# Memory projections as filler in the state space part and four norm gaps; the convolution moved from TensorE to VectorE, ScalarE and GpSimd

## The chip, the cores and the metric

The kernel runs on one core of a Trainium2 chip. The metric is device time in microseconds (us) of one execution. PE is TensorE, DVE is VectorE, ACT is ScalarE, POOL is GpSimd, SP the sync engine, whose queue loads the weights.

## What is computed

Two transformer blocks for 512 tokens of width 1024, all in f32. The first has two layers; each is a mixer, a cross attention to 256 memory rows and a squared-relu MLP, with a layer norm (m, a, f, numbered 0 and 1) after each. The mixer of layer 0 has a long causal depthwise convolution and a state space branch (SSD); the mixer of layer 1 is gated linear attention. The parts that the change touches:

```
def causal_depthwise_conv(x, w, b): ...                # width 31, one filter for each channel
def even_mixer(...):
    conv_val, conv_gate, z, xbc, dt = split(x @ w_in)
    u = causal_depthwise_conv(conv_val * sigmoid(conv_gate), conv_w, conv_b)
    u = silu(layer_norm(u, conv_ln_g, conv_ln_b))
    xs, bm, cm = split(silu(causal_depthwise_conv(xbc, ssm_conv_w, ssm_conv_b)))
    y = ssd_chunked(xs * dt, dt * a, bm, cm)            # 4 chunks of 128 tokens, 16 heads, state 128
    y = rms_norm((y + xs * d_skip) * silu(z), ssm_norm_g)
    return concatenate([u, y]) @ w_out
def memory_cross_attention(x, mem, w_q, w_k, w_v, w_o):
    q, k, v = x @ w_q, mem @ w_k, mem @ w_v            # k and v depend on mem alone
    ...
h = layer_norm(ALPHA * h + m, ...)                     # three times in each layer
```

The second block (three attention branches, gates, an output product) is not touched.

## The kernel before, in words

Each large product is made exact enough by splitting: an operand is `hi` (rounded to f32r) and `lo` (the rest), and `product3` (L546) issues three matmuls: hi hi, hi lo, lo hi (L548 to L550). The weights come in panels of 1 MB in the order of `PLAN` (L46): SP loads panel n into one of two `raw` slots, ACT writes its `w_hi` halves (`split_chunk`, L1205, L1203), DVE its `w_lo` halves (L1849, L1845), in four slots. PE goes through the same plan. A panel of kind FM gives two chunks of 128 channels by 512 tokens; FM_MEM the same with the 256 memory columns; TM two chunks of token rows; TM_MEM one. Chunks go to four PSUM banks, and PE waits until the bank's last chunk was read. Small products use four other banks in the order of `aux_plan` (L132). Every engine runs one instruction stream, written out by hand; semaphores order them, and an engine that waits holds back all that is behind it.

Start: x is transposed, then `xbc`, `conv_in` (eight panels, value and gate in turn) and `z`. ACT writes the sigmoid of a gate chunk (L1389), DVE multiplies (L2084) into `U`, ACT writes silu of z into h (L1395).

The convolution of width 31 has eight channel groups. Five (`DVE_CONV`) are done by DVE, two at a time, with 31 instructions a group: one `tensor_scalar` (L2102), thirty `scalar_tensor_tensor` (L2107), which read U and the running sum. Between taps DVE does `side_work`: a product into U or a split. Three groups (`PE_CONV`) are done by PE with diagonal matrices that POOL writes into three slots (L494, ident times the tap's weight) and a matmul that accumulates the tap (`convolve`, L774, two PE instructions a tap, 93 taps). 42 taps stand after `z`; the other 51 are spread over the eight waits of the state space part.

State space part, for each of four token tiles c: PE writes C B products, transposes xs and B (L804, L672); ACT copies xs and B (L1412, L1414); DVE multiplies XDT (L2161), XW (L2163) and M (L2167), then the skip (L2172); PE makes the outputs and the state (L827, L831, L834); DVE adds and gates (L2180, L2195); ACT squares and makes the rms factor (L1418 to L1423); DVE makes the next tile's `differences` (L2138 to L2142), ACT its `decays` (L1403 to L1405); DVE scales y, PE transposes it, ACT writes x_hi (L1429) and DVE x_lo (L2222). Then `even_out_ssm`, the norm of the convolution, `even_out_conv`.

Norm gaps. A row norm needs the last residual rows, ACT's factor, DVE's scaled rows (L1976), PE's transposes (`turn_rows`, `turn_rest`, L672) and the scaled columns with their hi and lo (L1991, L1300, L1872) before the next product can start. After the mixers (m0, m1) the memory is loaded, transposed (`turned_memory`) and split into y (`memory_operand`), and the four key panels `xk` and four value panels `xv` run there. In the gaps a0 and f0 (and a1) there is nothing but the norm; the first four chunks of the next stage are interleaved (`wide`). POOL applies the gains to the residual rows (`full_rows`, L505, L506).

Of the kernel before, what the change touches and what calls it, by code (L numbers as in the profile page):

```python
# [7 lines left out]
ALU = mybir.AluOpType  # L8
# [33 lines left out]
def weight_plan():  # L42
# [15 lines left out]
    add("z", "even_w_in", 0, range(2 * D, 3 * D, PANEL), TM)  # L58
    rows("even_out_ssm", "even_w_out", D)
    rows("even_out_conv", "even_w_out", 0)  # L60

    def attention(i):
        add(f"xk{i}", f"xa_w_k{i}", 0, range(0, D, PANEL), FM_MEM)
        add(f"xv{i}", f"xa_w_v{i}", 0, range(0, D, PANEL), TM_MEM)
        add(f"xq{i}", f"xa_w_q{i}", 0, range(0, D, PANEL), FM)
        rows(f"xo{i}", f"xa_w_o{i}", 0)
# [5 lines left out]

    attention(0)
    mlp(0)
    add("gla_qk", "odd_w_in", 0, range(0, D, PANEL), FM)
# [3 lines left out]
    rows("odd_out", "odd_w_out", 0)  # L79
    attention(1)  # L80
# [51 lines left out]
def aux_plan():  # L132

    e = [("x", k) for k in range(KC)] + [("par", i) for i in range(4)] + [("dt_rows",), ("dt",)]
    e += [("acs", 0)] + [("bc", 0, q) for q in range(4)]
# [7 lines left out]
    e += [("ln", "conv", i) for i in range(2)] + [("mem", 0, j) for j in range(4)]  # L143
# [31 lines left out]
    e += [("mem", 1, j) for j in range(4)] + ln("m1") + attention(1) + ln("a1")  # L175
# [55 lines left out]
FIRST_TAPS = 42  # L231
PE_TAPS = -(-(PE_CONV * CONV_W - FIRST_TAPS) // (2 * TT))


def build(nc, w, out):

    with ExitStack() as ctx:
# [5 lines left out]
        def sem(name):  # L243
# [32 lines left out]
        h_spill = nc.dram_tensor("h_spill", [P, KC * T], F32, kind="Internal").ap()  # L276

# [16 lines left out]
                 "diag_ready tap_done h_ready ln_hi hid_relu unit_max unit_exp p_ready log_ready b_ready eb_ready qkt_ready  "  # L294
# [40 lines left out]
        mem_in = area(10240, 2, D)  # L335
# [2313 lines left out]
```

## Time and profile before

| what | value |
|---|---|
| median of 3 runs | 2594.59 us (2591.99 to 2596.28) |
| the profiled execution | 2590.02 us |
| its span, first to last instruction | 2588.3 us |
| busy: PE, DVE, ACT, POOL | 2413.6 (93% of the span), 1307.3, 885.1, 218.3 us |
| mean granted clock of PE | 0.973 of full speed |

The span is the profiled execution's own; times of day in the rows below count from its start. Busy time of an engine is no measure of what it is worth: it counts only where the others wait for it.

### The profile page before, as it was taken

How to read it: one execution, taken by the hardware profiler on the slowest of the kernel's cores; microseconds unless marked ns; L12 is line 12 of the kernel's file. 1: busy time of each engine (PE TensorE's matmuls, PEld its weight loads, DVE VectorE, ACT ScalarE, POOL GpSimd, SP SyncE). 2: the span in 40 equal slices, each digit the busy share in tenths (PEclk: the TensorE clock that was granted, in tenths of full speed). 3: DMA queues.
4: the chain of work that ended last, by engine and by line, in shares of the span. 5: the costliest groups of instructions: out<-in, count | busy, mean ns of one | idle time of the engine just before them, and what ended most of it. 6: DMA issues, size and time to landing. Idle time of an engine off the chain costs nothing.

```text
span 2588.3 us, 29595 instructions
## 1 busy us (share of the span) xinstructions
PE 2413.6 (93%) x12162; PEld 1970.3 (76%) x12162; DVE 1307.3 (51%) x1960; ACT 885.1 (34%) x1542; POOL 218.3 (8%) x188
## 2 busy tenths in 40 slices
PE   6998988898999999999899899999989899999988
PEld 5877556796788888788788578888778688778666
DVE  4588667562573333735455384333543725523544
ACT  3421124343233223335333332332334615423343
POOL 0002530040040000300004030000000000000000
PEclk9999999999999999999899999999989999999999
DMA  4321002242233332221233123223322222132112
GB/s 132 101 83 48 17 1 98 98 147 65 65 99 107 94 108 95 76 75 50 82 114 130 45 73 127 94 88 98 98 98 82 66 65 66 49 98 66 33 33 106
DMA packets 175452, 211.69 MB, mean 82 GB/s; under 512 B 16251, under 2 KB 142662, under 8 KB 175062
## 3 DMA queue, kind: packets, MB, share of 16 engines
q1 hardware_dynamic: 166480, 191.90, 23.5%
q10 hardware_dynamic: 8838, 17.90, 1.9%
q8 instruction: 97, 1.59, 0.3%
q14 instruction: 37, 0.30, 0.0%
HBM read 205.59 MB, written 4.19 MB: 81 GB/s over the span
## 4 chain that ended last, share of the span: by engine, by line
PE 84%; DVE 8%; ACT 3%; issue 2%; POOL 1%; ACTq 1%; DVEq 0%
PE gemm L548 24%; PE gemm L549 23%; PE gemm L550 23%; PE gemm L774 2%; PE aux L672 2%; POOL work L494 1%; PE aux L889 1%; DVE w_lo L1849 1%; PE aux L870 1%; PE aux L1139 1%; PE aux L1161 1%; DVE work L2107 1%; PE aux L1152 1%; PE aux L827 1%; ACT w_hi L1205 0%
## 5 line engine op out<-in xcount | busy, mean ns | idle before, releaser
L1849 DVE TENSOR_TENSOR w_lo<-raw,w_hi 128x1024 fp32r<-128x1024 f32 x250 | 321.1, 1312 | 446.6 <-ACT w_hi L1205 446.4
L548 PE MATMUL gemm<-x_hi,w_hi 128*128 128x512 f32 x1288 | 516.3, 401 | 12.1 <-DVE w_lo L1849 7.2
L550 PE MATMUL gemm<-x_hi,w_lo 128*128 128x512 f32 x1288 | 505.2, 392 | 0.0
L549 PE MATMUL gemm<-x_lo,w_hi 128*128 128x512 f32 x1288 | 504.9, 392 | 0.0
L1205 ACT ACTIVATE w_hi<-raw 128x1024 fp32r<-128x1024 f32 x250 | 254.1, 1050 | 264.4 <-PE gemm L550 264.2
L548 PE MATMUL gemm<-w_hi,x_hi 128*128 128x256 f32 (+2 forms) x992 | 314.8, 317 | 6.5 <-DVE x_lo L1872 4.5
L548 PEld LDWEIGHTS gemm<-x_hi,w_hi 128*128 128x128 f32 x1288 | 243.6, 189 | 89.4 <-issue 27.4
L549 PE MATMUL gemm<-w_lo,x_hi 128*128 128x256 f32 (+2 forms) x992 | 309.6, 312 | 0.0
L550 PE MATMUL gemm<-w_hi,x_lo 128*128 128x256 f32 (+2 forms) x992 | 309.5, 312 | 0.0
L548 PE MATMUL gemm<-w_hi,y_hi 128*128 128x512 f32 (+1 forms) x768 | 289.3, 377 | 11.1 <-DVE w_lo L1845 6.2
L549 PE MATMUL gemm<-w_lo,y_hi 128*128 128x512 f32 (+1 forms) x768 | 288.1, 375 | 0.0
L550 PE MATMUL gemm<-w_hi,y_lo 128*128 128x512 f32 (+1 forms) x768 | 288.1, 375 | 0.0
L550 PEld LDWEIGHTS gemm<-x_hi,w_lo 128*128 128x128 f32 x1288 | 243.5, 189 | 52.0
L549 PEld LDWEIGHTS gemm<-x_lo,w_hi 128*128 128x128 f32 x1288 | 244.0, 189 | 47.2
L1845 DVE TENSOR_TENSOR w_lo<-raw,w_hi 128x1024 fp32r<-128x1024 f32 x112 | 134.7, 1223 | 175.7 <-ACT w_hi L1203 171.9
L548 PEld LDWEIGHTS gemm<-w_hi,x_hi 128*128 128x128 f32 x992 | 190.5, 192 | 23.7 <-issue 7.2
L549 PEld LDWEIGHTS gemm<-w_lo,x_hi 128*128 128x128 f32 x992 | 190.6, 192 | 11.1 <-issue 0.7
L550 PEld LDWEIGHTS gemm<-w_hi,x_lo 128*128 128x128 f32 x992 | 190.5, 192 | 10.5
L1203 ACT ACTIVATE w_hi<-raw 128x1024 fp32r<-128x1024 f32 x112 | 115.4, 1054 | 235.7 <-PE gemm L550 226.5
L548 PEld LDWEIGHTS gemm<-w_hi,y_hi 128*128 128x128 f32 x768 | 147.3, 192 | 37.7 <-DVE w_lo L1845 6.6
L549 PEld LDWEIGHTS gemm<-w_lo,y_hi 128*128 128x128 f32 x768 | 147.1, 192 | 25.3
L550 PEld LDWEIGHTS gemm<-w_hi,y_lo 128*128 128x128 f32 x768 | 146.9, 191 | 25.2
(306 smaller groups left out, 2894.6 us busy)
## 6 DMA issues: line engine op xcount, KB each, us to landing
raw<-in_mlp_w_dram SPq DMA_DIRECT2D x64, 1024.0 KB, 5.4
raw<-in_w_in_dram SPq DMA_DIRECT2D x31, 1024.0 KB, 5.3
raw<-in_even_w_in_dram SPq DMA_DIRECT2D x18, 1024.0 KB, 5.3
raw<-in_odd_w_in_dram SPq DMA_DIRECT2D x12, 1024.0 KB, 5.3
raw<-in_even_w_out_dram SPq DMA_DIRECT2D x8, 1024.0 KB, 5.1
raw<-in_xa_w_k_dram SPq DMA_DIRECT2D x8, 1024.0 KB, 5.0
raw<-in_xa_w_v_dram SPq DMA_DIRECT2D x8, 1024.0 KB, 5.1
raw<-in_xa_w_q_dram SPq DMA_DIRECT2D x8, 1024.0 KB, 5.1
```

The lines of the kernel that those rows point to most:

```text
L494: pool.tensor_scalar(DIAG[:, n % 3, :], ident[:, :], par_col("even_conv_w", i * KC + f), None, ALU.mult)\
L548: pe.matmul(dst, a_hi, b_hi, start=first, stop=False)
L549: pe.matmul(dst, a_hi, b_lo, start=False, stop=False)
L550: return pe.matmul(dst, a_lo, b_hi, start=False, stop=last)
L672: return pe.transpose(dst, src, ident[0:src.shape[0], 0:src.shape[0]])
L774: ins = pe.matmul(at["conv"][:, :], DIAG[:, n % 3, :], U[:, f, i:i + T], start=(i == 0), stop=(i == CONV_W - 1))
L827: ins = pe.matmul(dst[:, 64 * j:64 * j + 64], M[:, 8 * g + j, :], XDT[:, 8 * g + j, :], start=True, stop=True)
L870: ins = pe.matmul(dst[:, hh * MEM:(hh + 1) * MEM], XQ[:, k, t * P:(t + 1) * P], KT[:, k, :], start=(d == 0), stop=(d == 1))
L1203: act.activation(piece(w_hi, s), raw_piece(n, s % 2), ACT.Copy).then_inc(w_hi_ready, 1)
L1205: act.activation(w_hi[:, s % W_SLOTS, :, :], raw[:, n % RAW_SLOTS, :, (s % 2) * P:(s % 2 + 1) * P], ACT.Copy).then_inc(w_hi_ready, 1)
L1845: dve.tensor_tensor(piece(w_lo, s), raw_piece(s // 2, s % 2), piece(w_hi, s).bitcast(F32), ALU.subtract).then_inc(w_lo_ready, 1)
L1849: dve.tensor_tensor(w_lo[:, s % W_SLOTS, :, :], raw[:, s // 2 % RAW_SLOTS, :, half], w_hi[:, s % W_SLOTS, :, :].bitcast(F32), ALU.subtract)\
```

## The change

The keys and values of layer 0 (`xk0`, `xv0`, eight panels) are computed in the eight waits of the state space part, and are spilled to DRAM and loaded again ahead of the attention. Those of layer 1 are computed two panels at a time in the gaps m0 (`xk1a`), a0 (`xk1b`), f0 (`xv1a`) and m1 (`xv1b`), spilled likewise. The memory is loaded and transposed once, at the start; its operand lies in y, is spilled by a DMA on POOL's queue and loaded before three of the gaps' groups. The convolution has no PE part: DVE does groups 0, 1, 6, 7; for the pairs (2, 3) and (4, 5) ACT multiplies a tap for both groups (two instructions of 128x512) and POOL adds it to the sum (one instruction of 128x1024, 30 for each pair), with two tap buffers. The taps stand between ACT's other work by fixed counts. `memory_rows(g)` on ACT reads the chunks of memory panel g out of PSUM into x and y, issues the spill, and then splits panel g + 2 of the list. SBUF for this is taken from y, x and h. Some stages' first chunks are ordered by chunk instead of by column, and DVE's row norms of m0 and m1 follow their rows (`lagging`).

```diff
 def weight_plan():
     add("z", ...)
+    add("xk0", "xa_w_k0", 0, range(0, D, PANEL), FM_MEM)
+    add("xv0", "xa_w_v0", 0, range(0, D, PANEL), TM_MEM)
     rows("even_out_ssm", "even_w_out", D)
...
+    add("xk1a", "xa_w_k1", 0, [0, PANEL], FM_MEM)
     attention(0)
+    add("xk1b", "xa_w_k1", 0, [2 * PANEL, 3 * PANEL], FM_MEM)
     mlp(0)
+    add("xv1a", "xa_w_v1", 0, [0, PANEL], TM_MEM)
...
+    add("xv1b", "xa_w_v1", 0, [2 * PANEL, 3 * PANEL], TM_MEM)
     attention(1)
...
-PE_CONV = 3
-DVE_CONV = KC - PE_CONV
+POOL_CONV = ((2, 3), (4, 5))
+DVE_CONV = ((0, 1), (6, 7))
...
@@ POOL @@
-            for n in range(PE_CONV * CONV_W):
-                f, i = DVE_CONV + n // CONV_W, n % CONV_W
-                if n >= 3:
-                    wait_tap(pool, n - 3)
-                pool.tensor_scalar(DIAG[:, n % 3, :], ident[:, :], par_col("even_conv_w", i * KC + f), None, ALU.mult)\
-                    .then_inc(S["diag_ready"], 1)
+            aux_read(pool, "mem", 3)
+            pool.dma_start(mem_spill, y_mem).then_inc(S["mem_spilled"], 16)
+            for p, (f, _) in enumerate(POOL_CONV):
+                for i in range(1, CONV_W):
+                    n = (CONV_W - 1) * p + i - 1
+                    pool.wait_ge(S["taps_ready"], CONV_W * p + i + 1)
+                    pool.tensor_tensor(U[:, f:f + 2, CONV_W - 1:] if i == CONV_W - 1 else CONV_SUM, CONV_SUM,
+                                       CONV_TAP[:, n % 2], ALU.add).then_inc(S["tap_added"], 1)
+                    pool.wait_ge(S["tap_added"], n + 1)
...
+            pool.wait_ge(S["mem_spilled"], 16)
+            pool.wait_ge(S["reloaded"], 16)
+            load_memo()
+            full_rows(0)
+            wait_aux(pool, ("xpv", 0, KC - 1))
+            load_memo()
...
+            wait_aux(pool, ("gt", GH - 1, 1))
+            load_memo()
@@ PE @@
+            def filled_norm(name, src, stage, loads):
+                pe.wait_ge(S["memo_loaded"], 16 * loads)
+                gemm(stage, MEMO_HI, MEMO_LO, panels=1)
+                turn_rows(name, src)
+                gemm(stage, MEMO_HI, MEMO_LO, panels=1)
...
+            def memory_products(g):
+                gemm("xk0" if g < 4 else "xv0", MEM_HI, MEM_LO, panels=1)
+            gemm("xbc", x_hi, x_lo, panels=1)
+            turned_memory()
+            gemm("xbc", x_hi, x_lo, panels=2)
+            gemm("conv_in", x_hi, x_lo, panels=2)
             running_sums(0)
+            gemm("conv_in", x_hi, x_lo, panels=6)
+            gemm("z", x_hi, x_lo, panels=3)
             sums_as_rows(0)
+            gemm("z", x_hi, x_lo, panels=1)
...
-                convolve(at["tap"] + PE_TAPS)
+                memory_products(2 * c)
                 pe.wait_ge(S["m_ready"], c + 1)
...
-                convolve(at["tap"] + PE_TAPS)
+                memory_products(2 * c + 1)
                 pe.wait_ge(S["y_gated"], c + 1)
...
             def cross_attention(i):
-                gemm(f"xk{i}", y_hi, y_lo, ready=lambda k: aux_read(pe, "mem", i, k // 2))
-                turn_rows(f"m{i}", h)
-                gemm(f"xv{i}", y_hi, y_lo, panels=2)
-                turn_rest(f"m{i}", h)
-                gemm(f"xv{i}", y_hi, y_lo, panels=2)
-                gemm(f"xq{i}", x_hi, x_lo, ready=lambda k: column_ready(f"m{i}", k))
+                filled_norm(f"m{i}", h, ("xk1a", "xv1b")[i], (1, 3)[i])
+                gemm(f"xq{i}", x_hi, x_lo, wide="chunks", **row_fill(f"m{i}", h))
+                pe.wait_ge(S["kv_loaded"], 48 * (i + 1))
...
@@ ACT @@
+            def conv_taps(count):
+                for _ in range(count):
+                    n = at["tap"]
+                    if n == len(POOL_CONV) * CONV_W:
+                        return
+                    p, i = n // CONV_W, n % CONV_W
+                    m = (CONV_W - 1) * p + i - 1
...
+                        if p:
+                            act.wait_ge(S["tap_added"], (CONV_W - 1) * p)
+                    elif m >= 2:
+                        act.wait_ge(S["tap_added"], m - 1)
+                    for c in range(2):
...
+                            ins = act.activation(CONV_TAP[:, m % 2, c, :], src, ACT.Identity, scale=scale)
+                    ins.then_inc(S["taps_ready"], 1)
             for f in range(KC):
                 split_to(FIRST_PANEL["conv_in"] + f + 2)
...
                 free_chunk(act.activation(SG[:, f % 2, :], bank[:, :], ACT.Sigmoid), c)
+                conv_taps((0, 0, 0, 0, 2, 4, 4, 4)[f])
             for n in range(4):
                 split_to(FIRST_PANEL["z"] + n + 1)
                 for t2 in range(2):
...
+                    conv_taps(3)
+            split_to(FIRST_PANEL["xk0"] + 1)
...
             for c in range(TT):
...
                 free_aux(act.activation(BT...), ("bt", c))
+                conv_taps(3)
                 act.wait_ge(S["gated"], c + 1)
...
+                memory_rows(2 * c)
+                conv_taps(4)
                 if c + 1 < TT:
                     decays(c + 1)
...
                     ins.then_inc(x_hi_done, 1)
+                conv_taps(4)
+                memory_rows(2 * c + 1)
 # memory_rows(g): evacuates panel g's chunks into x and y, issues the spill, then split_to(FIRST_PANEL["xk0"] + g + 2)
@@ DVE @@
-            for f0 in range(0, DVE_CONV, 2):
+            for part, fs in enumerate(DVE_CONV):
...
             differences(0)
+            split_to(FIRST_PANEL["xk0"] + 1)
             for c in range(TT):
...
                 ins.then_inc(S["y_gated"], 1)
+                split_to(FIRST_PANEL["xk0"] + 2 * c + 2)
+                if c == 3:
+                    dve.wait_ge(S["v_out"], 48)
...
+                split_to(FIRST_PANEL["xk0"] + 2 * c + 3)
...
+            def filled_columns(name, fill, follow):
+                split_to(FIRST_PANEL[fill] + 1)
+                for half in range(2):
+                    split_to(follow + half)
+                    columns(name, range(4 * half, 4 * half + 4))
+            residual_moments("even_out_conv", **lagging("m0"))
+            filled_columns("m0", "xk1a", FIRST_PANEL["xq0"])
```

## Rows read from the trace of the kernel before

**Rows 1.** The page's part 4 (the chain of waits that ended last), by engine.

```profile
PE 84%; DVE 8%; ACT 3%; issue 2%; POOL 1%; ACTq 1%; DVEq 0%
```

**Rows 2.** Stretches: us, busy PE, PEld, DVE, ACT, POOL (instructions), PEclk, DMA share, GB/s.

```profile
159.00:237.00 78.00, 76.55 (x516) 70.53 (x515) 65.81 (x94) 20.25 (x26) 0.00 (x0) 1.00 0.25 82
...
237.00:285.00 48.00, 39.17 (x94) 17.30 (x94) 36.67 (x48) 1.07 (x1) 36.91 (x42) 0.89 0.07 22
...
285.00:411.00 126.00, 102.91 (x474) 63.46 (x472) 83.48 (x192) 30.54 (x81) 44.89 (x48) 0.96 0.01 1
...
511.10:569.10 58.00, 53.48 (x434) 52.91 (x433) 43.66 (x46) 28.68 (x47) 15.12 (x9) 0.97 0.40 128
...
702.70:719.80 17.10, 14.13 (x69) 11.14 (x68) 14.43 (x20) 6.47 (x11) 0.00 (x0) 0.90 0.20 61
...
515.00:538.30 23.30, 23.27 (x194) 23.30 (x195) 12.88 (x14) 11.03 (x23) 0.00 (x0) 1.00 0.46 144
...
539.80:551.80 12.00, 12.00 (x101) 11.85 (x100) 10.16 (x12) 5.85 (x8) 0.00 (x0) 1.00 0.37 117
```

**Rows 3.** The chain that ended last, in order of time: start, us, what.

```profile
237.10 9.87 POOL work L494
...
1146.74 2.37 DVE w_lo L1849 x2
```

**Rows 4.** Single lines: duration in ns, min/median/max; first and last start.

```profile
L1849 DVE TENSOR_TENSOR w_lo<-raw,w_hi x10: 1217/1222/1226, 164.8 to 218.5; 128x1024 fp32r<-128x1024 f32 x10
...
L505 POOL TENSOR_TENSOR h<-h,work x40: 1282/1735/2286, 553.7 to 1553.4; 128x512 f32<-128x512 f32 x40
...
L1533 ACT ACTIVATE work<-work x64: 630/632/634, 726.2 to 1829.4; 128x512 f32<-128x512 f32 x64
...
L1203 ACT ACTIVATE w_hi<-raw x112: 1039/1059/1105, 225.2 to 2561.5; 128x1024 fp32r<-128x1024 f32 x112
```

**Rows 5.** The timeline of DVE: start, us, line, operation, count.

```profile
235.55 10.68 DVE L2107 SCALAR_TENSOR_TENSOR work<-work,par 128x512 f32<-128x512 f32 x16
...
246.26 0.55 DVE L2102 TENSOR_SCALAR work<-work,par 128x512 f32<-128x512 f32 x1
...
285.14 0.16 DVE L2138 TENSOR_TENSOR sm<-aux,sm 128x4 f32<-128x4 f32 x1 [0.88 <-PE aux L791]
```

**Rows 6.** The timelines of DVE (first row) and POOL (second row) at 565.

```profile
564.96 4.53 DVE L1849 TENSOR_TENSOR w_lo<-raw,w_hi 128x1024 fp32r<-128x1024 f32 x2
...
566.25 2.15 POOL L506 TENSOR_TENSOR h<-h,work 128x512 f32<-128x512 f32 x1
```

**Rows 7.** The timeline of ACT; in brackets idle time before, and its releaser.

```profile
160.94 0.60 ACT L1389 ACTIVATE work<-gemm 128x512 f32<-128x512 f32 x1 [4.32 <-PE gemm L550]
...
290.01 0.23 ACT L1403 ACTIVATE sm<-sm 128x32 f32<-128x32 f32 x1 [51.93 <-DVEq L2146]
...
292.05 1.06 ACT L1412 ACTIVATE work<-aux 128x512 f32<-128x512 f32 x2
...
311.20 0.23 ACT L1403 ACTIVATE sm<-sm 128x32 f32<-128x32 f32 x1 [4.18 <-DVEq L2146]
...
316.30 0.64 ACT L1412 ACTIVATE work<-aux 128x512 f32<-128x512 f32 x1
...
349.16 0.65 ACT L1412 ACTIVATE work<-aux 128x512 f32<-128x512 f32 x1
...
383.68 0.65 ACT L1412 ACTIVATE work<-aux 128x512 f32<-128x512 f32 x1
```

**Rows 8.** The timeline of PE.

```profile
511.05 1.91 PE L672 MATMUL aux<-ident,work 128*128 128x128 f32 x16
```

**Rows 9.** Stretches, one line alone: L2107 (DVE busy), then L774 (PE, PEld busy).

```profile
163.50:189.40 25.90, 17.82 (x27) 1.00 0.26 82
...
285.00:411.00 126.00, 48.14 (x102) 17.81 (x102) 0.96 0.01 1
```

**Rows 10.** DMA issues: count, KB each, median us to landing.

```profile
h<-h_spill ACTq DMA_DIRECT2D x1, 2048.0 KB, 8.0
```

More of the change, by code:

```diff
@@ L524, in _ @@
         def _(pe):
-            at = dict(panel=0, chunk=0, aux=0, tap=0, conv=None, gate=0, dst=None)
+            at = dict(panel=0, chunk=0, aux=0, gate=0, dst=None)
             def next_chunk():
@@ L1178, in _ @@
         def _(act):
-            at = dict(step=0, split=0, gate=0, ln=0, sq=0)
+            at = dict(step=0, split=0, gate=0, ln=0, sq=0, tap=0)
             def step(ins):
@@ new lines, in stage_keys @@
+            def stage_keys(stage, half):
+                c = stage_chunk(stage) + 2 * half
+                if stage == "xk1b" and half == 0:
+                    act.wait_ge(S["k_out"], 32)
+                for s in range(2):
+                    bank = wait_chunk(act, c + s)
+                    free_chunk(act.activation(STAGE[:, (2 * half + s) * MEM:(2 * half + s + 1) * MEM], bank[:, 0:MEM],
+                                              ACT.Copy), c + s)
+                if half:
+                    for n in range(4):
+                        chunk_read(act, stage_chunk(stage) + n)
+                    act.dma_start(k_spill[1][:, 0:D] if stage == "xk1a" else k_spill[1][:, D:2 * D], STAGE)\
+                       .then_inc(S["k_out"], 16)
@@ new lines, in last_values, with load_values @@
+            def last_values(half):
+                c = stage_chunk("xv1b") + half
+                bank = wait_chunk(act, c)
+                free_chunk(act.activation(VM[:, :, 512 + half * PANEL:512 + (half + 1) * PANEL],
+                                          bank[:, :].rearrange("p (t n) -> p t n", t=2), ACT.Copy), c)
+            def load_values(i, panels):
+                cols = slice(0, panels * PANEL)
+                for t in range(2):
+                    act.dma_start(VM[:, t, cols].rearrange("p (n c) -> p n c", c=PANEL),
+                                  v_spill[i][:, 0:panels * 2 * PANEL].rearrange("p (n t c) -> p t n c", t=2, c=PANEL)[:, t])\
+                       .then_inc(S["kv_loaded"], 16)
@@ L2292, in mlp @@
                         residual_moments(st, 28, **lagging("f0"))
-                        columns("f0", range(KC), beside=lambda k: split_to(at["split"] // 2) if k == 0 else None)
+                        filled_columns("f0", "xv1a", FIRST_PANEL["gla_qk"])
                     else:
```

315 lines of the change are left out of this document (176 added, 139 removed).

## The prediction

> **What bounds the kernel now.** First the busy times and the chain of waits: PE is busy 93% of the span and holds 84% of the chain that ended last, so time goes only where PE's own work or a wait of PE goes [rows 1]. Then the table by stretch, for the places that the change touches [rows 2]. From 159 to 237 (second half of `conv_in`, `z`) PE works 76.55 of 78 us. From 237 to 285 it runs convolution taps only, 39.17 of 48 us, at a granted clock of 0.89. From 285 to 411 (state space part) it is busy 102.91 of 126 us, 51 of the 93 taps among them. Then the norm gaps: m0 takes 58.0 us, nearly all of it the eight memory panels, which are more than the norm needs to hide (m1 has the same panels); a0, with nothing but the norm, takes 17.1, of which PE works 14.13 (f0 is like it). The chain shows who paced the taps at 237: POOL, where one diagonal matrix took 9.87 us [rows 3]. The rows of single lines give the prices [rows 4].
>
> **The change, step by step**, against the profiled execution's 2590.0 us (1.7 us more than its span, 4.6 us under the median of the runs, 2594.59).
>
> *1. Conv_in, z and the taps, up to DVE's first `differences`.* Before, they start at 285.1 [rows 5]. Removed from PE: 93 taps of two matmuls each, and DVE's fifth channel. Added: 60 POOL additions of 128x1024, each fed by two ACT products. With nothing in the way DVE's four channels would end where the pair loop ends before, at 246.2 [rows 5], plus a few us; but DVE and POOL do not run beside each other. Where both have two SBUF inputs, two `w_lo` take 4.53 us beside POOL and 2.37 us alone, and a POOL addition takes 2.15 us where one alone takes 1.28 [rows 3, 4, 6]: they alternate. The 2.16 us that POOL added to the pair is the port time of two 512-column additions, so of one of 1024 columns; doubling the free one gives 2.56. Bounds 2.16 to 2.56; I take 2.3, between the ends and on the side of the blocked row, since here too POOL nearly always finds DVE at work.
>
> ACT's first tap follows the sigmoid of f=4 at 161.5 [rows 7]; the 16 memory transposes, now ahead of it, are 1.91 us of PE [rows 8]. Two taps are four products of 0.63 us [rows 4]: the first addition at 166.0. By the counts, 38 taps (14 in `conv_in`, 24 in `z`) lie ahead of the state space part, that is 36 additions: 82.8 us. DVE still has 27 tap instructions of its first pair [rows 9] and 60 of its second, at 0.667 us in a row (16 in 10.68 [rows 5]): 58.0; and 10 `w_lo` [rows 4] at 1.19: 11.9. POOL stands still for two taps (2.5 us) between its pairs, since the second base waits for 30 additions. Sum 166.0 + 82.8 + 58.0 + 11.9 + 2.5 = 321.2, against 285.1: **+36**. ACT is in order: while it waits for an addition, the splits and the evacuations of `z` wait behind it, and then PE, so POOL's lateness cannot stay POOL's own. High end, with 2.56: +45. Low end: only 31 additions must come before ACT leaves `z` and the differences run beside the rest: 166.0 + 67.0 + 58.0 + 11.9 + 2.5 = 305.4, then four `w_hi` of 1.06, so ACT's `decays` at 309.6 against 290.0 [rows 7]: +20.
>
> Here a rule is weighed. The rows show that DVE's stream of paired taps kept POOL's small instruction out for 9.87 us, until a single-input instruction came at 246.26 [rows 3, 5]. The Trainium skill, SBUF — State Buffer, "Who interferes with whom", says that whichever of the two engines starts first holds the shared pair of ports for its whole instruction and the other is fully blocked. By that rule the two take turns and step 1 is +36; by the row DVE goes first and step 1 is nearer to +20. The total of port time is the same by both, and I keep +36.
>
> *2. The four tiles of the state space part.* I count from one first XS copy to the next: 24.3, 32.9 and 34.5 us before, then 27.3 to the start of `even_out_ssm` at 411.0 [rows 7, 2]. PE's filler changes from 13 taps to two memory panels, 2 x 5.83 us (23.3 us for four [rows 2]). Added to ACT in a tile: four chunk evacuations, four `w_hi`, and 3 + 4 + 4 taps (tiles 0 and 1; two in tile 2). (a) Three additions fall between DVE's XDT, XW and M products, which all read two SBUF inputs: 6.9 us. (b) Ahead of `decays` ACT waited 4.2 us for DVE [rows 7]; now 0.8 + 2.1 us of evacuation and splits, two taps at once (2.5) and two at POOL's pace (4.6) stand there, 10.0: +5.8. (c) Between x_hi and the next XS copy, 2.0 us before [rows 7], stand four taps (7.1) and 2.9 us of evacuation and splits: +10.0. Tile 0: +22.7. Tile 1: the same, less 5.8, since there PE's filler set part of the 32.9: +16.9. Tile 2: two additions and 2.9 us of splits against the 5.8: +2. Tile 3: 0; its wait for three value spills is about as long as the relief of PE. Together **+42**. Low end, port time alone: 22 additions x 2.16, 14 DVE instructions of 1.22 [rows 4] and 8 `w_lo` make 74.1 us for tiles 0 and 1 against 57.1: +17. High end +48.
>
> *3. The norm gaps.* m0: two panels (11.65) and 32 transposes (3.8) for 58.0: -42.5; m1 with its value panels (12.0 [rows 2]): -42.2. a0 and f0 gain two panels each, 11.65 and 12.0, and lose their idle time, 17.1 - 14.13 = 3.0 [rows 2]: +8.7 and +9.0. POOL's `full_rows` runs beside DVE's splits as before; 1.3 us each for m0 and m1. Sum **-64**. The splits of the first fill panel are done ahead, so PE starts it at once, and the norm's last row and columns are covered by the second panel and by the first chunks of the stage that follows. Bounds -70 (the first matmuls of a0 and f0, held up by their operands, give back 1.7 us more each) to -58.
>
> *4. Moves at no cost.* The memory operand is spilled once and loaded three times on POOL's queue, keys and values are spilled and loaded on ACT's. A transfer of 2048 KB lands in 8.0 us [rows 10], and each load has more than 40 us of `even_out`, `xo` or `odd_out` before its first reader. Without that cover it would cost PE about 10 us at each gap. The ACT waits for spills stand behind longer work. The weight loads, which share the DMA engines, fill 0.46 of them at most in these stretches [rows 2].
>
> **Sum**: 36 + 42 - 64 = +14, so 2604 on the profiled execution's base and **2608 us** on the median's. Ends: 20 + 17 - 70 = -33 (2562) and 45 + 48 - 58 = +35 (2630).
>
> **Rivals.** *A, POOL runs beside DVE (2515 us).* For it: the additions are one engine's own work and PE's 101 us of taps and POOL waits really go. Against: the alternation in [rows 6]. Then ACT leaves `z` at 166.0 + 31 x 2.56 + 2.5 = 247.9, decays come at 252.1 (-38); the tiles lose (b) and (c) but not (a): +16, +10, -3; with -64 that is -79. *B, serial but mostly hidden (2567 us).* DVE's stream goes first, as in [rows 3], and in the tiles POOL works while ACT and PE do the rest: 20 + 17 - 64 = -27. It decides as soon as ACT's taps find their buffer free. *C, PE's clock (2635 us).* PE idles far more now from 166 to 321 and in the tiles; with 9 us idle of 48 it was already granted 0.89 [rows 2]. The tiles hold 102.9 - 48.1 = 54.8 us of PE work besides taps [rows 2, 9], most of it on their chain; at 1.2 instead of 2.4 GHz for half of it that is +27 on the forecast. It decides when the granted clock of the tiles falls under about 0.8. *D, the memory operand comes late (2638 us)*: its loads wait behind POOL's other work, 10 us at each of the three. By a rule of the Trainium skill (SBUF — State Buffer, "SBUF: two separate sides") a DMA issued from GpSimd needs it to write the descriptors, and DVE can lock it out; no run here shows a DMA on POOL's queue.
>
> **How the numbers follow.** Forecast 0.48, A 0.13, B 0.22, C 0.12, D 0.05. The forecast's own range, 2590 to 2630, is nearly all slower by over 0.2% (5 us, what a measurement of this kernel can tell from no change), a tenth of all within it. Faster: A, B and a little of the forecast, 0.36; same 0.11; slower 0.53. The range leaves out A and the far side of C and D: 2555 to 2645.
>
> **What would show it.** Step 1: POOL additions of 2.2 to 3.5 us from 166 on, DVE tap instructions beside them spread to 2 us and more, ACT idle ahead of its tap products "until POOL", the first `differences` at 315 to 330. Step 2: XS copies 45 to 50 us apart in tiles 0 and 1. Step 3: m0 and m1 gaps near 16 us, no PE wait there on a DMA. Wrong if POOL's additions run at 2.5 us with DVE's taps still 0.67 us apart (A), if the differences come before 300 (B), or if PE waits for `memo` (D).

## The result, and the profile after

The changed kernel takes 2614.54 us (median of 4 runs, 2611.80 to 2616.34) against 2594.43 us (4 runs): the ratio is 1.0081, 95% interval 1.0068 to 1.0094. It is slower by 20.1 us; forecast were +14 and a time of 2608. The profiled execution takes 2611.80 us, its span is 2609.7 us, 21.4 us over that of before, and the steps below are read from it.

The page's part 1 (PE's and DVE's, ACT's and POOL's busy time) and the first line of its chain, after:

```profile
PE 2349.8 (90%) x11960; PEld 1953.6 (75%) x11960; DVE 1354.5 (52%) x1925; ACT 959.5 (37%) x1659; POOL 321.0 (12%) x159
...
PE 78%; DVE 10%; ACT 5%; POOL 4%; issue 2%; ACTq 1%; DVEq 0%; POOLq 0%
```

PE works 64 us less than before, and the time rises all the same: PE's share of the chain falls from 84% [rows 1] to 78%, and POOL, DVE and ACT take it over. The span can be cut at two marks, ACT's first decay exponential and PE's first matmul of `even_out_ssm`:

| stretch | before | after | difference | forecast |
|---|---|---|---|---|
| start to ACT's first decays | 290.01 | 325.67 | +35.7 | +36 |
| decays to `even_out_ssm` (four tiles) | 120.99 | 166.85 | +45.9 | +42 |
| `even_out_ssm` to the end | 2177.3 | 2117.2 | -60.1 | -64 |
| span | 2588.3 | 2609.7 | +21.4 | +14 |

**Start to decays.** The timelines of DVE, POOL and ACT show it (start, us, engine, line, operation, count; in brackets the idle time before it and what ended it):

```profile
171.31 2.92 POOL L515 TENSOR_TENSOR y_plain<-y_plain 128x1024 f32<-128x1024 f32 x1 [69.06 <-ACT y_plain L1479]
...
175.24 6.96 DVE L2243 SCALAR_TENSOR_TENSOR y_plain<-work,par,y_plain 128x512 f32<-128x512 f32 x4
...
205.90 55.51 POOL L515 TENSOR_TENSOR y_plain<-y_plain 128x1024 f32<-128x1024 f32 x20 [18.21 <-ACT y_plain L1479]
...
240.83 1.22 DVE L1981 TENSOR_TENSOR w_lo<-raw,w_hi 128x1024 fp32r<-128x1024 f32 x1 [16.98 <-ACT w_hi L1236]
...
272.44 36.99 DVE L2243 SCALAR_TENSOR_TENSOR y_plain<-work,par,y_plain 128x512 f32<-128x512 f32 x46
...
285.77 27.18 POOL L515 TENSOR_TENSOR y_plain<-y_plain 128x1024 f32<-128x1024 f32 x1 [5.38 <-ACT y_plain L1479]
...
310.79 0.16 DVE L2267 TENSOR_TENSOR sm<-aux,sm 128x4 f32<-128x4 f32 x1
...
312.99 1.33 ACT L1479 ACTIVATE y_plain<-work,par 128x512 f32<-128x512 f32 x2 [26.14 <-POOL y_plain L515]
...
325.67 0.23 ACT L1540 ACTIVATE sm<-sm 128x32 f32<-128x32 f32 x1
```

The table by stretch (columns as in [rows 2]) for the same time and then for the four tiles, each from one first XS copy to the next:

```profile
171.30:321.10 149.80, 84.03 (x536) 77.16 (x534) 127.23 (x128) 64.16 (x94) 117.32 (x34) 0.76 0.11 36
...
327.71:370.89 43.18, 27.40 (x188) 24.97 (x188) 36.67 (x50) 26.01 (x52) 28.63 (x11) 0.82 0.16 50
...
370.89:426.41 55.52, 35.30 (x192) 29.46 (x192) 41.16 (x55) 26.14 (x52) 30.21 (x12) 0.72 0.14 46
...
426.41:465.81 39.40, 30.83 (x204) 27.94 (x205) 31.52 (x55) 14.80 (x31) 5.81 (x3) 0.86 0.26 82
...
465.81:492.52 26.71, 21.77 (x135) 18.30 (x134) 19.81 (x26) 8.21 (x22) 0.00 (x0) 0.87 0.16 51
```

A group of four taps takes DVE 6.96 us beside POOL, where 16 in a row took 10.68 [rows 5], and POOL's additions of 1024 columns take 55.5 us for twenty. In the first stretch, from POOL's first addition to the end of the 34th, DVE's and POOL's records together cover 145.9 of 149.8 us (starts and ends of all of them merged): hardly a moment has neither at work, and what the two would take one after the other fills the stretch. That is the serial sum of step 1. One part looks different from what I had drawn: at 285.77 one addition takes 27.18 us, because DVE's last 46 taps run through first, and ACT stands still behind it for 26.14 us.

**The tiles** last 43.2, 55.5, 39.4 and 26.7 us; before 24.3, 32.9, 34.5 and 27.3 [rows 7, 2]. The timeline of DVE in tile 1 shows the additions between its products (an instruction of 1024 columns takes 1.2 us alone [rows 4]):

```profile
374.63 2.94 DVE L2290 TENSOR_TENSOR work<-work,sm 128x1024 f32<-128x1024 f32 x1
...
377.61 3.29 DVE L2292 TENSOR_TENSOR work<-work,sm 128x1024 f32<-128x1024 f32 x1
...
380.81 4.54 DVE L2296 TENSOR_TENSOR work<-work 128x1024 f32<-128x1024 f32 x2
```

**The norm gaps** lose what was forecast but for a wait that is the same in all four (timeline of PE, at m0, a0, f0 and m1; then the chain of waits that leads to the first of them):

```profile
606.20 0.30 PE L705 MATMUL aux<-ident,h 128*128 128x128 f32 x1 [2.29 <-ACT work L1363]
...
756.50 0.63 PE L705 MATMUL aux<-ident,h 128*128 128x128 f32 x4 [2.28 <-ACT work L1363]
...
1125.06 0.41 PE L705 MATMUL aux<-ident,h 128*128 128x128 f32 x2 [2.49 <-ACT work L1377]
...
1398.97 0.30 PE L705 MATMUL aux<-ident,h 128*128 128x128 f32 x1 [2.43 <-ACT work L1387]
```

```profile
596.74 1.06 ACT w_hi L1236
...
597.82 2.36 DVE w_lo L1981 x2
...
600.18 1.44 DVE work L2123 x2
...
604.77 0.63 ACT x_hi L1331
...
605.40 0.56 ACT work L1363 x2
...
606.20 0.63 PE aux L705 x4
```

The second panel gives PE 6 us of cover; the chain by the splits, the scaled columns, x_hi and the evacuation of the keys takes 9.5 us from 596.7.

**The start** holds a term that I had not listed. ACT's timeline, after:

```profile
3.26 0.47 ACTq L1400 DMA_DIRECT2D y_plain<-in_mem_dram  x1
...
8.81 1.65 ACTq L1413 DMA_DIRECT2D work<-in_even_conv_w_dram  x2
...
10.49 2.54 ACTq L1415 DMA_DIRECT2D w_small<-in_even_w_in_dram  x1
...
19.39 1.06 ACT L1236 ACTIVATE w_hi<-raw 128x1024 fp32r<-128x1024 f32 x1
```

The memory's load is now issued ahead of nineteen small DMAs, and late ones of these take longer to issue (1.65 and 2.54 us; what they take without it stands with e11_late_memory). ACT gets to its first weight halves at 19.39, and PE's first large product runs from 31.05 to 71.10 instead of 27.62 to 66.12.

### The profile page after: what moved, and what is told of

It reads as the page before. It is cut to its first block, busy times and chain, and to the rows that moved or that the text cites. A ratio compares the mean times of both kernels' runs of the same rounds, so it can differ in the third digit from the quotient of the medians.

```text
span 2609.7 us, 29328 instructions
## 1 busy us (share of the span) xinstructions
PE 2349.8 (90%) x11960; PEld 1953.6 (75%) x11960; DVE 1354.5 (52%) x1925; ACT 959.5 (37%) x1659; POOL 321.0 (12%) x159
## 4 chain that ended last, share of the span: by engine, by line
PE 78%; DVE 10%; ACT 5%; POOL 4%; issue 2%; ACTq 1%; DVEq 0%; POOLq 0%
PE gemm L578 23%; PE gemm L579 22%; PE gemm L580 22%; POOL y_plain L515 4%; PE aux L705 2%; DVE w_lo L1981 2%; PE aux L917 1%; DVE y_plain L2243 1%; ACT w_hi L1236 1%; PE aux L898 1%; PE aux L1170 1%; PE aux L859 1%; PE aux L1192 1%; DVE work L2296 1%; ACT y_plain L1479 1%
## 5 line engine op out<-in xcount | busy, mean ns | idle before, releaser
L1981 DVE TENSOR_TENSOR w_lo<-raw,w_hi 128x1024 fp32r<-128x1024 f32 x250 | 342.0, 1397 | 447.2 <-ACT w_hi L1236 447.0
L578 PE MATMUL gemm<-w_hi,y_hi 128*128 128x512 f32 (+1 forms) x704 | 270.6, 384 | 6.3 <-DVE w_lo L1977 6.3
L579 PE MATMUL gemm<-w_lo,y_hi 128*128 128x512 f32 (+1 forms) x704 | 269.5, 383 | 0.0
L580 PE MATMUL gemm<-w_hi,y_lo 128*128 128x512 f32 x640 | 250.6, 392 | 0.0
L578 PEld LDWEIGHTS gemm<-w_hi,x_hi 128*128 128x128 f32 x992 | 192.2, 194 | 45.9 <-DVE w_lo L1981 17.6
L1977 DVE TENSOR_TENSOR w_lo<-raw,w_hi 128x1024 fp32r<-128x1024 f32 x112 | 134.6, 1221 | 172.2 <-ACT w_hi L1234 168.6
L579 PEld LDWEIGHTS gemm<-w_lo,x_hi 128*128 128x128 f32 x992 | 192.4, 194 | 10.9 <-issue 0.7
L515 POOL TENSOR_TENSOR y_plain<-y_plain 128x1024 f32<-128x1024 f32 x58 | 182.4, 3145 | 144.0 <-ACT y_plain L1479 140.4
L578 PEld LDWEIGHTS gemm<-w_hi,y_hi 128*128 128x128 f32 x704 | 134.6, 191 | 32.2 <-DVE w_lo L1977 6.7
L579 PEld LDWEIGHTS gemm<-w_lo,y_hi 128*128 128x128 f32 x704 | 134.3, 191 | 25.4 <-issue 0.2
```

The lines of the kernel that those rows point to most:

```text
L515: pool.tensor_tensor(U[:, f:f + 2, CONV_W - 1:] if i == CONV_W - 1 else CONV_SUM, CONV_SUM, CONV_TAP[:, n % 2], ALU.add).then_inc(S["tap_a ...
L578: pe.matmul(dst, a_hi, b_hi, start=first, stop=False)
L579: pe.matmul(dst, a_hi, b_lo, start=False, stop=False)
L580: return pe.matmul(dst, a_lo, b_hi, start=False, stop=last)
L1977: dve.tensor_tensor(piece(w_lo, s), raw_piece(s // 2, s % 2), piece(w_hi, s).bitcast(F32), ALU.subtract).then_inc(w_lo_ready, 1)
L1981: dve.tensor_tensor(w_lo[:, s % W_SLOTS, :, :], raw[:, s // 2 % RAW_SLOTS, :, half], w_hi[:, s % W_SLOTS, :, :].bitcast(F32), ALU.subtract)\
```

## The experiments

All times in us. "Decays" is the start of ACT's first decay exponential, "tiles" the time from there to `even_out_ssm`, "rest" what follows to the end of the span; these three are of the profiled execution, "time" is the median of the runs. Times without an interval are single runs.

| kernel | decays | tiles | rest | time | ratio (95%) |
|---|---|---|---|---|---|
| before | 290.0 | 121.0 | 2177.3 | 2594.4 | |
| changed | 325.7 | 166.9 | 2117.2 | 2614.5 | 1.0081 (1.0068 to 1.0094) |
| e1_short_adds | 269.5 | 140.2 | 2119.8 | 2531.6 | |
| e2_dve_all | 339.9 | 129.8 | 2123.5 | 2593.4 | 0.9997 (0.9987 to 1.0007) |
| e3_pe2_act | 298.8 | 128.4 | 2123.6 | 2552.4 | 0.9842 (0.9827 to 0.9856) |
| e4_pe2_pool | 302.9 | 129.6 | 2123.5 | 2558.5 | 0.9865 (0.9845 to 0.9884) |
| e5_short_taps | 279.8 | 167.7 | 2117.1 | 2566.7 | |
| e6_short_products | 321.1 | 164.6 | 2124.1 | 2608.8 | 1.0063 (1.0039 to 1.0086) |
| e7_warm | 326.3 | 173.4 | 2121.0 | 2621.6 | 1.0111 (1.0096 to 1.0126) |
| e8_bubble | 329.4 | 167.4 | 2117.2 | 2618.0 | 1.0099 (1.0082 to 1.0116) |
| e9_both_short | 271.8 | 132.3 | 2117.1 | 2523.3 | |
| e10_both_short_bubble | 265.7 | 135.1 | 2117.8 | 2520.3 | |
| e11_late_memory | 320.8 | 166.9 | 2117.1 | 2609.5 | 1.0057 (1.0043 to 1.0071) |
| e12_pe2_late_memory | 295.8 | 128.5 | 2123.7 | 2550.5 | 0.9828 (0.9815 to 0.9841) |

The rest, the same code in all but the first row except for what ACT waits for in a norm, comes out between 2117 and 2124: 7 us is what its comparison between kernels leaves open.

The theory that the expectations call the port theory is that of the prediction: DVE and POOL share something that only one of the two can use at a time. What the traces show of it is that the two alternate and that their times add up.

**e1_short_adds: POOL's part made small.**

```diff
-pool.tensor_tensor(... CONV_SUM, CONV_SUM, CONV_TAP[:, n % 2], ALU.add)
+pool.tensor_tensor((...)[:, :, 0:8], CONV_SUM[:, :, 0:8], CONV_TAP[:, n % 2, :, 0:8], ALU.add)
```

> The changed kernel, but each of POOL's 60 additions covers 8 of the 512 columns (the rest of four convolution channels is left out); ACT's products, their places and all waits stay. Port theory (DVE and POOL cannot run beside each other, so POOL's additions and DVE's taps add up): POOL takes next to nothing, DVE's taps go back to 0.667 us, ACT's decays of the first tile come near 252 instead of 325.7, the tiles lose most of their 46 us, and the time falls to 2500 to 2530. Rival (ACT's queue: it is the products themselves and their place between splits and evacuations that hold up DVE and PE): the time stays at 2590 or above, with ACT's decays after 300. Rival (PE's clock makes the tiles long): decays near 252, but the tiles stay within 10 us of 167.

Decays 56 us earlier, tiles 26.7 us shorter, 2531.6 us: the port theory, not ACT's queue; the clock has at most a part in the tiles (rival C). The decays come later than the expected 252, though, and the time is 1.6 us above the range. The timeline of POOL shows one reason: an addition of 16 elements a partition that lasts 18.96 us, with ACT behind it. It explains some 4 us: the decays come 8.8 us behind DVE's first differences (260.73), before the change 4.9. Why the differences themselves came later than that expectation allows is open.

```profile
241.82 18.96 POOL L515 TENSOR_TENSOR y_plain<-y_plain 128x16 f32<-128x16 f32 x1 [7.55 <-ACT y_plain L1479]
```

**e5_short_taps: the mirror, DVE's part made small.**

```diff
-ins = dve.scalar_tensor_tensor(... else acc, U[:, f, i:i + T], ..., acc, ALU.mult, ALU.add)
+ins = dve.scalar_tensor_tensor((... else acc)[:, 0:8], U[:, f, i:i + 8], ..., acc[:, 0:8], ALU.mult, ALU.add)
```

> The changed kernel, but DVE's fused taps (60 of each pair) cover 8 of the 512 columns, so most of the other four convolution channels is left out; POOL's additions and ACT's products are whole. Port theory, the mirror of e1_short_adds: POOL's additions run at their free 2.4 us, 36 of them and its waits bring ACT's decays to 262 to 275 instead of 325.7; the tiles keep their 167 (no convolution tap of DVE lies there): 2550 to 2565. Rival (ACT's queue: products and their places): decays stay after 310, 2600 or above.

Decays at 279.8, tiles 167.7, 2566.7 us. The sizes are some 5 and 2 us above what was expected, the theory holds: with the other side's taps gone, the same additions run mostly at 2.4 us (24 of them in 64.88) and ACT's queue, unchanged, is through 46 us earlier. The tiles, where no fused tap lies, don't move.

```profile
167.91 2.40 POOL L515 TENSOR_TENSOR y_plain<-y_plain 128x1024 f32<-128x1024 f32 x1 [67.33 <-ACT y_plain L1479]
...
191.85 64.88 POOL L515 TENSOR_TENSOR y_plain<-y_plain 128x1024 f32<-128x1024 f32 x24 [9.10 <-ACT y_plain L1479]
```

**e6_short_products: ACT's part made small.**

```diff
-act.activation(CONV_TAP[:, m % 2, c, :], src, ACT.Identity, scale=scale)
+act.activation(CONV_TAP[:, m % 2, c, 0:8], src[:, 0:8], ACT.Identity, scale=scale)
...
-pool.tensor_tensor(..., CONV_SUM, CONV_TAP[:, n % 2], ALU.add)
+pool.tensor_tensor(..., CONV_SUM, U[:, f:f + 2, i:i + T], ALU.add)
```

> The changed kernel, but ACT's products (all but the first of each pair) cover 8 of 512 columns and POOL adds the unscaled inputs instead, at full size: four channels get wrong weights, ACT loses about 100 of its 120 products' time, POOL and DVE do all that they did. Port theory: the port stays full, decays within 8 us of 325.7, the tiles give back at most 10 us of their 46: 2598 to 2615. Rival (ACT's queue): ACT's 1.3 us a tap are the pace, decays 20 us earlier or more, 2590 or below.

Decays 4.6 us earlier, tiles 2.3 us shorter, 2608.8 us, as the port theory has it. While the port is full, ACT's products cost next to nothing.

**e2_dve_all: no helper at all.**

```diff
-POOL_CONV = ((2, 3), (4, 5))
-DVE_CONV = ((0, 1), (6, 7))
+POOL_CONV = ()
+DVE_CONV = ((0, 1), (2, 3), (4, 5), (6, 7))
```

> The changed kernel, but DVE convolves all eight channels in four pairs; no ACT products, no POOL additions. Port theory: a tap of two channels costs DVE 1.33 us, while the addition that it replaces held the port for over 2.2, so although DVE now does all of it before the first differences (near 330, decays near 335, +9 against the changed kernel) the tiles lose their POOL waits (-36 to -40): 2575 to 2600, faster than the changed kernel. Rival (POOL is a true helper, its work lies beside DVE's): 62 tap pairs more on DVE's stream, +83 at the decays, less the tiles: 2640 or more.

2593.4 us, 21 us faster than the changed kernel, inside the range of the port theory. DVE convolves all eight channels alone and gives ACT its decays only 14 us later than with two helpers; the tiles get back 37 of their 46 us.

**e9_both_short: ACT's products made small too.**

With the edit of e1_short_adds:

```diff
-act.activation(CONV_TAP[:, m % 2, c, :], src, ACT.Identity, scale=scale)
+act.activation(CONV_TAP[:, m % 2, c, 0:8], src[:, 0:8], ACT.Identity, scale=scale)
```

> The changed kernel with both halves of the tap small: ACT's products and POOL's additions cover 8 of 512 columns (four convolution channels left out); order, waits and memory panels stay. It tells what is left of e1_short_adds (decays 269.8, tiles 139.9 us) when ACT's products go too. If the products cost ACT's queue what the traces suggest (DVE idle 18 us for w_hi halves that stand behind products; ten products' time in each of two tiles): decays near 252 to 260, tiles 128 to 133 as in e2_dve_all, which has neither, 2502 to 2515. If products cost nothing: decays 265 to 270, tiles 137 or more, 2525 or above.

The tiles answer as expected, 132.3 us; so of their +45.9 us some 27 go with POOL's additions (166.9 to 140.2; PE's slower clock goes with them, see rival C), 8 with ACT's products (140.2 to 132.3), and 11 are left, of which e2_dve_all, with neither, still has 8.8: the memory panels with their evacuations and splits. The decays do not answer, 271.8, 2 us later than in e1_short_adds, and so the time, 2523.3, lies between the two expectations. A POOL addition of 0.22 us was kept out for 27.12 us this time, and ACT with it:

```profile
232.79 27.12 POOL L515 TENSOR_TENSOR y_plain<-y_plain 128x16 f32<-128x16 f32 x1 [3.37 <-ACT y_plain L1479]
...
260.32 1.52 ACT L1476 ACTIVATE y_plain<-work,par 128x512 f32<-128x512 f32 x2 [27.29 <-POOL work L515]
```

**e8_bubble and e10_both_short_bubble: seven gaps in DVE's stream.** Both have this edit, the one on the changed kernel, the other on e9_both_short.

```diff
                         added[f] = at["step"]
+                    if part == 1 and i % 4 == 0 and 0 < i < CONV_W - 1:
+                        dve.wait_ge(dve_step, at["step"])
                     if i % 2 == 0:
                         side_work()
```

> The changed kernel, but in the second pair DVE waits, after every fourth tap index, for its own last tap: seven gaps of about 0.1 us in a stream that has none and that kept one POOL addition out for 27.2 us. Port theory: POOL gets in at a gap, the 27 us go, DVE ends its taps later by as much, ACT's decays stay within 5 us of 325.7 and the time within 5 us of 2614.5. Rival (the addition that was kept out is the loss: ACT stood still for 26 us behind it): decays and time 15 to 26 us earlier.

> e9_both_short with e8_bubble's seven waits of DVE for its own last tap in the second pair. In e9_both_short one POOL addition of 0.22 us was kept out for 27.1 us; ACT stood behind it until DVE's taps had ended, and its decays came 12.1 us after DVE's first differences (before the change 5.1). Where the port is not full, what is kept out should cost: without the seven waits' 1 us, the decays come 5 us after the differences, near 265 instead of 272.0, and the time 5 to 8 us lower. If ACT's other work sets the 12 us, nothing changes.

```profile
273.05 50.16 DVE L2243 SCALAR_TENSOR_TENSOR y_plain<-work,par,y_plain 128x512 f32<-128x512 f32 x46
...
286.38 16.56 POOL L515 TENSOR_TENSOR y_plain<-y_plain 128x1024 f32<-128x1024 f32 x6 [5.39 <-ACT y_plain L1479]
```

```profile
232.98 0.80 POOL L515 TENSOR_TENSOR y_plain<-y_plain 128x16 f32<-128x16 f32 x1 [3.30 <-ACT y_plain L1479]
...
265.72 0.23 ACT L1540 ACTIVATE sm<-sm 128x32 f32<-128x32 f32 x1 [13.27 <-DVEq L2277]
```

In e8_bubble the long addition is gone: six additions in 16.56 us, and DVE's 46 taps take 50.16 us instead of 36.99 (see 272.44 above). Decays +3.8 us, time +3.5 us: the 27 us were no loss, only an order. POOL did not come in at one of the gaps, though: its addition arrived 7 taps after one, at 286.38, and was let in at the next tap, 3.4 us ahead of the next gap. In e6_short_products, without gaps, an addition that arrived after 7 taps was let in as well, so that the gaps did it fits the count in the last section and is not shown. In e10_both_short_bubble, where the port has room, the decays come 4.9 us after the first differences (260.86) instead of 11.9, 6 us earlier, as expected; the time falls by 3.0 us, less than the expected 5 to 8, because the tiles took 2.8 us longer, and why is open. Both are single runs, and runs of the changed kernel differ by up to 4.5 us; the 6 us stand in the traces.

**e3_pe2_act and e4_pe2_pool: the convolution without additions on POOL.** The memory panels stay in the tiles and gaps; PE gets two channels, all 62 taps behind `z`, DVE six.

```diff
-POOL_CONV = ((2, 3), (4, 5))
-DVE_CONV = ((0, 1), (6, 7))
+POOL_CONV = ()
+DVE_CONV = ((0, 1), (2, 3), (4, 5))
+PE_CONV = (6, 7)
...
             gemm("z", x_hi, x_lo, panels=1)
             aux_read(pe, "mem", 3)
+            convolve(PE_TAPS)
...
+# e3_pe2_act, on ACT:
+    act.activation(DIAG[:, n % 8, :], ident[:, :], ACT.Identity, scale=par_col("even_conv_w", i * KC + f))
+# e4_pe2_pool, on POOL:
+    pool.tensor_scalar(DIAG[:, n % 8, :], ident[:, :], par_col("even_conv_w", i * KC + f), None, ALU.mult)
```

> The changed kernel with its memory panels where they are, but the convolution without POOL: DVE has six channels in three pairs, PE two (62 taps of two matmuls, all behind z), and ACT, idle there, writes the diagonal matrices into eight slots. Port theory: DVE's stream ends near 288, PE's taps (0.86 us each) near 292, decays near 294 (+4 against the kernel before), the tiles within 8 us of before, the norm gaps keep their -60: 2530 to 2555. Rival (the memory panels in the tiles cost the 46 us there, not POOL): the tiles stay at 150 us or more and the time comes to 2575 or above.

> As e3_pe2_act, but POOL writes the diagonal matrices (0.6 us each), as in the kernel before, with eight slots instead of three. If a stream of paired DVE taps keeps POOL out until DVE does something else (as at 237 in the kernel before and at 285 in the changed one): PE gets eight taps ahead, then waits for DVE's stream to end near 288, and does the other taps behind it: decays near 335, 2575 to 2590. If the two engines take turns, instruction by instruction: POOL's 0.6 us fits between taps, DVE ends some 20 to 35 us later at most, PE's taps are not held up by more than that: 2540 to 2565.

```profile
252.45 38.51 DVE L2290 SCALAR_TENSOR_TENSOR y_plain<-work,par,y_plain 128x512 f32<-128x512 f32 x58
...
291.37 0.40 ACT L1534 ACTIVATE y_plain<-ident,par 128x128 f32<-128x128 f32 x1 [0.46 <-PE gemm L829]
...
298.24 0.69 ACT L1589 ACTIVATE work<-gemm,par 128x512 f32<-128x512 f32 x1 [5.89 <-PE gemm L829]
```

```profile
245.62 6.29 POOL L532 TENSOR_SCALAR y_plain<-ident,par 128x128 f32<-128x128 f32 x1 [137.40 <-PE gemm L831]
...
251.90 41.78 POOL L532 TENSOR_SCALAR y_plain<-ident,par 128x128 f32<-128x128 f32 x53
...
252.15 44.48 DVE L2283 SCALAR_TENSOR_TENSOR y_plain<-work,par,y_plain 128x512 f32<-128x512 f32 x58
```

e3_pe2_act takes 2552.4 us, 1.6% less than before: the tiles come to 128.4 us with all eight memory panels in them, so the panels were never what made them long. DVE's last 58 taps in one run take 0.66 us each, PE's taps end at 298 and set the decays. In e4_pe2_pool POOL is kept out once, for 6.29 us, and then takes turns with DVE, one instruction each: 53 matrices in 41.78 us beside 58 taps in 44.48, so DVE ends 5.7 us later than in e3_pe2_act. The time, 2558.5, is that of taking turns; being kept out until DVE's end did not come true here.

**e7_warm: PE's clock.**

```diff
                 if c + 1 < TT:
+                    warm(30)    # 30 matmuls of 128x512 into the next chunk's bank, overwritten later
                     running_sums(c + 1)
```

> The changed kernel with 30 extra matmuls (results thrown away) in tiles 0 to 2, where PE waits 9 to 13 us before the running sums. Port theory: PE's clock is a consequence only, the time stays within 4 us of 2614.5. Clock rival (matmuls of tile 1 at 1.2 instead of 2.4 GHz took 18.6 instead of 9.8 us on the chain): the granted clock of tile 1 rises from 0.72 to over 0.9 and the time falls by 8 to 15 us.

```profile
371.00:427.00 56.00, 41.36 (x228) 35.48 (x228) 41.26 (x54) 27.03 (x52) 31.59 (x13) 0.84 0.13 45
```

Neither came true: the granted clock of tile 1 rose only from 0.72 to 0.84, and the time rose by 7.1 us. Tile 1 itself got 0.7 us shorter (54.8 us), tiles 0 and 2 got 4.6 and 1.7 us longer. On the chain that ended last PE holds 8.4 us of tile 1 in the changed kernel, not the 18.6 that the expectation took, and 7.6 in this run (rival C below has the rows). Of the 4.0 us that the slow clock costs there, the run got back 0.8, while tiles 0 and 2 lost 6.3.

**e11_late_memory and e12_pe2_late_memory: the term at the start.** The first is on the changed kernel, the second on e3_pe2_act.

```diff
             for t in range(TT):
                 act.dma_start(h[:, t, :], x_rows[:, t, :]).then_inc(S["x_loaded"], 16)
-            act.dma_start(mem_in, ...).then_inc(S["mem_loaded"], 16)
...
                 free_aux(act.activation(par[:, r:r + PAR_ROWS[g]], ...), ("par", g))
+            act.dma_start(mem_in, ...).then_inc(S["mem_loaded"], 16)
```

> The changed kernel, but ACT issues the memory's load behind the parameters' transposes instead of ahead of 20 other DMA issues. In the changed kernel ACT began its first weight halves at 19.39 us, before it at 15.98, with one issue of 3.94 us ahead of them. If the moved DMA is the cause, ACT's first halves return to about 16, PE's first product comes 3.4 us earlier, the memory still lands well before its transposes at 82, and the whole time falls by 2 to 4 us, to about 2611. If the late start has another cause, nothing moves.

> e3_pe2_act with the same move. If the moved DMA is the cause: 2 to 4 us below e3_pe2_act, 2548 to 2551, the fastest of all correct versions; if not, 2552 as e3_pe2_act.

```profile
8.29 0.76 ACTq L1412 DMA_DIRECT2D work<-in_even_conv_w_dram  x2
...
9.07 0.41 ACTq L1414 DMA_DIRECT2D w_small<-in_even_w_in_dram  x1
...
16.07 3.90 ACT L1236 ACTIVATE w_hi<-raw 128x1024 fp32r<-128x1024 f32 x4
...
166.44 2.90 POOL L515 TENSOR_TENSOR y_plain<-y_plain 128x1024 f32<-128x1024 f32 x1 [69.06 <-ACT y_plain L1479]
```

The two issues take 0.76 and 0.41 us instead of 1.65 and 2.54, ACT starts at 16.07 again, POOL's first addition comes at 166.44 instead of 171.31, and the time is 2609.5 us, 5.1 us below the changed kernel (expected 2 to 4). e12_pe2_late_memory takes 2550.5 us, 1.9 below e3_pe2_act, and is the fastest of the versions that leave nothing out: 0.9828 of the kernel before. The intervals of their ratios overlap; what tells them apart is that the decays come 3.0 us earlier in the trace.

## Why the prediction was right

The direction and the mechanism came true, the size nearly: forecast +14, measured +20.1, and the three steps of the sum are off by 0, 4 and 4 us. Inside the first, larger errors cancel, and that part is luck. Point by point:

*Step 1, +36 forecast, +35.7 measured; the mechanism right, the exact size luck.* "They alternate" is what the rows show, and the sum of port times is what e1_short_adds and e5_short_taps confirm from either side. Taking either partner away frees 46 to 56 us, and taking ACT's products away frees 4.6 (e6_short_products). The kept-out addition changes who goes first and not the total, as I wrote of rule and row ("the total of port time is the same by both"): e8_bubble. It did not bring the step "nearer to +20" either, because ACT's decays wait for POOL's additions and not only for DVE.

What failed in it is its end. The sum was made for DVE's "first `differences`", 321.2, with "315 to 330" as the sign; they came at 310.79, only 25.6 us later than before, because DVE's last taps had gone ahead of POOL. What came at 321.10 is the end of the last addition for which ACT waits ahead of the decays, and the decays follow 4.6 us behind that. In e8_bubble, where the two take turns to the end, the differences come at 324.57 and the decays at 329.42.

Inside the sum the errors cancel. The start: "the first addition at 166.0" was 171.31, since step 4 let "moves at no cost" hold the spills and loads only and passed over the memory's first load, which moved to the head of ACT's issues; e11_late_memory puts the addition at 166.44 and takes 5 us off the total. Against this stand two of the "36 additions": ACT's last product ahead of the decays waits for the 34th, and two more run behind it, which is 2 x 2.3 = 4.6 us. And an addition took some 2.2 us of the port instead of 2.3 (an estimate: of the 145.9 us, DVE's own 84 taps, 10 `w_lo` and a few others take some 71 at their undisturbed durations; the rest is shared by 34 additions), which is some 3 us more.

*Step 2, +42 forecast, +45.9 measured.* By tiles the forecast was +22.7, +16.9, +2 and 0; measured are +18.9, +22.7, +4.9 and -0.6. Parts (b) and (c) came out: from ACT's rms factor to `decays` +5.8 and +4.6 us in tiles 0 and 1 (forecast 5.8), from x_hi to the next XS copy +10.0 and +10.9 (forecast 10.0). The term that was mis-sized is (a), from the XS copy to the rms factor: +4.2 for 6.9 in tile 0, and +8.2 for 1.1 in tile 1, where "there PE's filler set part of the 32.9" was to give back 5.8 us. This relief does not come without POOL either: in e3_pe2_act, at a granted clock of 0.91, that part of tile 1 takes 22.5 us, before the change 22.1. Together (a) was 4.4 us too small, about what the step lacks. The reason holds: without POOL the tiles lose 27 us, without ACT's products 8 more.

*Step 3, -64 forecast, -60.1 measured (2123.6 instead of 2117.2 for the same code in e3_pe2_act makes it uncertain by some 6 us).* The step that failed is "the norm's last row and columns are covered by the second panel and by the first chunks of the stage that follows". PE waits 2.29, 2.28, 2.49 and 2.43 us there, 9.5 in all, of which the sum had 2.6 in another name (POOL beside DVE).

*Step 4* holds for the memory operand: PE waits for `memo` at none of the gaps. A row of the DMA issues gives what no row of before could, the time of a load on POOL's queue:

```profile
memo<-mem_spill POOLq DMA_DIRECT2D x3, 2048.0 KB, 9.0
```

It lands in 9.0 us, ahead of its first reader each time. It fails for the load at the start, see step 1.

*The rivals.* A (POOL beside DVE) fell: POOL's additions are 2.4 us alone and 2.7 to 3.3 beside DVE, and DVE's taps stretch with them. B (serial, but hidden) fell with the decays at +35.7; its opening, that DVE's stream goes first, happened at 285.77, but the port had no room in which to hide POOL's work. C (the clock) is in the records, 0.72 to 0.87 in the tiles against 0.90 to 1.00 before, and tile 1 is under the 0.8 from which I let it decide. It did not decide there: its direct price can be read on the chain that ended last, in tile 1 (first after, then before; L859 and L863 after are L827 and L831 before, the products that make the outputs and the state).

```profile
385.42 3.29 PE aux L859 x16
388.70 1.81 PE aux L863 x2
390.51 3.32 PE aux L859 x16
```

```profile
326.62 1.73 PE aux L827 x16
...
329.27 1.75 PE aux L827 x16
```

They take 8.4 us at a granted clock of 0.53, close to the lower level of 1.2 GHz; before, 4.4 at 1.00, the upper level of 2.4 GHz (with the 0.9 of L831 between the two rows). That is 4.0 of the tile's +22.7 us. Over all four tiles PE's matmuls are busy 115.3 us in the changed kernel and 104.6 in e1_short_adds, where they are as many: of the 26.7 us that e1_short_adds gives back there, at most about 10.7 are the clock's (0.82 to 0.97 there). D did not occur.

## What to carry to other kernels

Before work goes to an idle engine, ask through which port it goes: an engine that is idle by its own busy time (POOL at 8%) is no free place if the engine beside it needs the same port for its own operands, and a helper that needs some 2.2 us of the port for what the helped engine does in 1.33 us slows both. Where the work of a full stretch is moved, sum the shared resource's time, not each engine's; and test with the size, not the instruction, by shrinking one partner and then the other. When a DMA is moved to the head of a queue, look at what the same engine issues behind it.

## What the runs showed of the hardware that was not expected

A run of fused taps on DVE, issued back to back, can keep POOL out to its end. I counted, in the ten kernels' traces with both (120 to 330 us), how many taps DVE had begun since its last other instruction, its last gap or POOL's last turn, when a POOL instruction began. At up to four taps, all 214 were let in within one DVE instruction. Seven were kept out, after 5, 8, 8, 8, 11, 27 and 32 taps, for 27.1, 27.2, 27.2, 27.2, 19.0, 9.9 and 6.3 us, until the run of taps ended or had an instruction of another kind; two that came after 7 were let in. Size is no matter: 0.22 us of work waited 27.12 us. Once the two alternate, they go on doing so, through 53 instructions in e4_pe2_pool. The Trainium skill, SBUF — State Buffer, "Who interferes with whom", has the one that starts first hold the pair for its whole instruction, the other blocked. The alternation agrees (6.96 us for four taps, see above); being kept out over up to 40 instructions (e9_both_short; 37 at 285.77 in the changed kernel) goes beyond it, and there the measurement decides. What tells the two cases apart, between 5 and 8 taps above all, is not settled.
